# Expert weights of a routed MoE layer held in six ring places, with each block's down product inside the block

## The diff under test

The place `landing`, its loads and GpSimd's copies are gone: all six units are loaded straight into the ring, in the order 0 to 5. TensorE has a loop over experts with a loop over the expert's blocks inside. A block reads quarters 0 to 3, with the two combines of block b-1 between them, then spreads the weights, gathers for block b+1, writes the bias rows for block b+1, and does its own down product with units 4 and 5. A unit's place is still released in the last block of its expert. VectorE adds the sums of block b-1 before it clamps the gate of block b, and turns the gathered rows for b+1 after the transpose of the activations. The small arrays have other places in SBUF, the constants come in other parts, and the rows of b_down are loaded later.

```diff
-            def expert_block(b, expert, before_expert, load_next):
+            def gate_up(b, unit, count):
                 pe.wait_ge(hgT_copied, b + 1)
-                pe.wait_ge(bias_hot_ready, b + 1)
-                pe.wait_ge(gate_clamped, b)
-                pe.wait_ge(up_clamped, b)
-                bias_rows()
-                gate_up_quarter(0, expert)
-                gate_up_quarter(1, expert)
-                pe.wait_ge(act_turned, b)
-                down(before_expert)
-                pe.wait_ge(weight_hot_ready, b)
+                gate_up_quarter(0, unit, count)
+                pe.wait_ge(y_copied, b)
+                pe.wait_ge(selw_ready, b)
+                combine(0)
+                gate_up_quarter(1, unit, count)
+                pe.wait_ge(added, 2 * b)
+                combine(1)
+                gate_up_quarter(2, unit, count)
+                gate_up_quarter(3, unit, count)
+
+            def turn_and_down(b, unit, count):
+                pe.wait_ge(weight_hot_ready, b + 1)
+                pe.wait_ge(added, 2 * b + 1)
                 spread_weights()
                 pe.wait_ge(sel_ready, b + 2)
                 pe.wait_ge(hg_turned, b + 1)
                 gather(b + 1)
-                gate_up_quarter(2, expert)
-                next_expert = load_next()
-                pe.wait_ge(y_copied, b)
-                pe.wait_ge(selw_ready, b)
-                combine(0)
-                gate_up_quarter(3, expert)
-                pe.wait_ge(added, 2 * b - 1)
-                combine(1)
-                pe.reg_mov(expert_last, expert)
-                pe.reg_mov(expert_now, next_expert)
+                pe.wait_ge(bias_hot_ready, b + 2)
+                pe.wait_ge(gate_clamped, b + 1)
+                pe.wait_ge(up_clamped, b + 1)
+                bias_rows()
+                pe.wait_ge(act_turned, b + 1)
+                down(unit, count)
...
+            def expert(k, unit, count):
+                with pe.Fori(blocks_to(k - 1), blocks_to(k)) as b:
+                    gate_up(b, unit, count)
+                    turn_and_down(b, unit, count)
+            with pe.Fori(1, NE) as k:
+                expert(k, 0, lambda n: k * 16 + landed_count(n))
...
             # GpSimd
-            with pool.Fori(1, NE) as e:
...
-                    pool.wait_ge(unit_read[n], before)
-                    pool.wait_ge(landing_filled[i], filled)
-                    for piece in range(PIECES):
...
-                        pool.tensor_copy(ring[:, moe_slot[n], part], landing[i][:, part])\
-                            .then_inc(piece_moved[i], 1)
...
             # SyncE
-            with sp.Fori(2, NE - 1) as e:
...
-                expert_weights(bass.ds(this, 1), before)
-                for i in range(LANDINGS):
-                    sp.wait_ge(piece_moved[i], PIECES * e + PIECES)
-                    fill_landing(i, bass.ds(after, 1))
+            with sp.Fori(2, NE) as k:
...
+                last = blocks_to(k - 1)
                 for i in range(RING):
+                    sp.wait_ge(unit_read[i], last)
+                    expert_unit(this, 0, i)
```

More of the change, by code:

```diff
@@ L126, in const_pack @@
     late = n
-    put("before", (i[:, None] < i[None, :]).astype(np.float32))
     put("slots", np.tile(np.arange(SLOTS), (P, 1)).astype(np.float32))
     put("slot_place", ((i % SLOTS)[:, None] + 1 + SLOTS * np.arange(ROUNDS)[None, :]).astype(np.float32))
-    put("round_start", np.tile(np.repeat(-1.0 - SLOTS * np.arange(ROUNDS), NE), (P, 1)).astype(np.float32))
+    cond_at = n
     cond = np.zeros((9, NT), np.float32)
@@ L135, in const_pack, with build @@
     put("cond_hot", cond)
+    route_at = n
+    put("before", (i[:, None] < i[None, :]).astype(np.float32))
+    put("round_start", np.tile(np.repeat(-1.0 - SLOTS * np.arange(ROUNDS), NE), (P, 1)).astype(np.float32))
     put("number", i[:, None].astype(np.float32))
     put("rounds", np.tile(np.arange(1, ROUNDS) * SLOTS + 0.5, (P, 1)).astype(np.float32))
-    return np.concatenate(cols, 1), at, keep, late
-def build(nc, I, O, const_at, n_const, n_keep, n_late):
+    return np.concatenate(cols, 1), at, (keep, late, cond_at, route_at)
+def build(nc, I, O, const_at, n_const, parts):
+    n_keep, n_late, n_cond, n_route = parts
     ctx = ExitStack()
@@ L161, in build @@
         oT = sb("oT", [P, H, NT])
[L162 removed]
+        hmT_wide = sb("hmT", [P, H * NT + 64])
+        hmT = hmT_wide[:, 0:H * NT].rearrange("p (h t) -> p h t", h=H)
         region = sb("region", [P, REGION + KT * NT])
@@ L171, in const @@
                 return keep[0:rows, a:a + m]
+            if a >= n_route:
+                return route_const[0:rows, a - n_route:a - n_route + m]
+            if a >= n_cond:
+                return cond_const[0:rows, a - n_cond:a - n_cond + m]
             if a >= n_late:
@@ L261, in build @@
         mT = G.take(KT, NT)
+        HIGH = REGION + KT * NT - UNIT
         E = Area(0)
+        bias_f32 = region[:, 0:2 * FF]
         h2_tok = E.take(3, D)
+        x1_at = E.at
         accT = E.take(KT, NT)
-        fin_at = E.at
-        bias_f32 = Area(E.at + KT * NT).take(2 * FF)
+        hg_next = E.take(8, SLOTS)
+        bd_rows = Area(E.at).take(D)
         act_g = E.take(WIDE)
@@ L271, in build @@
         act_u = E.take(WIDE)
-        hg_next = E.take(8, SLOTS)
         y_rows = E.take(WIDE)
         actT = E.take(8, SLOTS)
-        hgT = E.take(8, SLOTS)
-        fin_junk = E.take(512)
-        fin_add = E.take(512)
+        pos_at = E.at
+        pos = E.take(3, ROUNDS * NE)
         sel = E.take(3, SLOTS)
[L279 to L283, removed]
@@ L301, in build @@
[L301 to L314, removed]
@@ L315, in build @@
-        assert E.at <= REGION - KT * NT
-        pos = E.take(3, ROUNDS * NE)
+        late_const = E.take(n_cond - n_late)
+        eq = E.take(3, NE)
+        assert E.at <= HIGH
+        T = Area(x1_at)
+        x1_sq = [T.take(NT) for _ in range(5)]
+        hot4 = T.take(3, TOPK, NE)
+        hot4w = T.take(3, TOPK, NE)
+        assert T.at <= x1_at + KT * NT
+        T = Area(x1_at)
+        reached = T.take(3, NE)
+        step_row = T.take(2 * NE + 1)
+        step_of = T.take(3)
+        least_row = T.take(NE)
@@ new lines, in build @@
+        least8 = T.take(8)
+        plan_row = T.take(N_LIST)
+        assert T.at <= x1_at + 5 * NT
+        T = Area(max(pos_at, front_area.at + 2 * KT * NT))
+        logits = T.take(3, NE)
+        mask = T.take(3, NE)
+        top8 = T.take(3, 8)
+        idxf = T.take(3, 8)
+        ew = T.take(3, 4)
+        esum = T.take(3)
+        shift_logits = T.take(NE)
+        b_rt = T.take(NE)
+        last_sq = T.take(NT)
+        part_logits = T.take(NT)
+        assert T.at <= pos_at + 3 * ROUNDS * NE + 3 * SLOTS
@@ new lines, in build @@
+        T = Area(HIGH)
+        shift_rows = T.take(D)
+        cond_const = T.take(n_route - n_cond)
+        oT_words = oT[:].rearrange("p h t -> p (h t)")
+        gu_bias = oT_words.bitcast(BF16)[0:3 * NE, 0:2 * FF]
+        wts = oT_words[:, FF:FF + 3 * NE].rearrange("p (j e) -> p j e", j=3)
+        begun = oT_words[:, FF + 3 * NE:FF + 3 * NE + N_LIST]
+        active = oT_words[:, FF + 3 * NE + N_LIST:FF + 3 * NE + 2 * N_LIST]
+        plan = oT_words[:, FF + 3 * NE + 2 * N_LIST:FF + 3 * NE + 2 * N_LIST + 2 + ROUNDS]
@@ new lines, in build @@
+        selwT = rstd[:]
+        w_rt = rstd[:, TS:NT].rearrange("p (k e) -> p k e", k=KT)
+        hgT = cT[:]
+        spare = hmT_wide[:].bitcast(BF16)
+        place_weight = spare[0:3 * NE, 0:2 * NT]
+        weight_hot = spare[0:3 * NE, 2 * NT:2 * NT + P]
+        wT = hmT_wide[:, 384:384 + NT]
+        split_rows = hmT_wide[:, 704:704 + 2 * NT]
+        split_f32 = split_rows[0:3 * NE, :]
+        x1_sq += [hmT_wide[:, 0:NT], hmT_wide[:, NT:2 * NT], last_sq]
+        route_const = hmT_wide[:, 704:704 + n_const - n_route]
@@ L317, in build @@
+        assert n_const - n_route <= 2 * NT
+        fin_sums = sb("fin_sums", [P, 10])
+        fin_ss, fin_rstd = fin_sums[:, 0:6], fin_sums[:, 6:9]
+        sums_word = fin_sums[0:1, 9:10]
+        top_ix = sb("top_ix", [P, 3, 8], U32)
+        least_ix = sb("least_ix", [1, 8], U32)
         y_out = h2_tok
         y_pairs = y_out.rearrange("p j (c r f) -> p j r c f", r=2, f=P)
-        gain_pairs = fin_gain.rearrange("p (c r f) -> p r c f", r=2, f=P)
-        top_ix = sb("top_ix", [P, 3, 8], U32)
@@ L421, in build @@
         bias_in = sem("bias_in")
-        landing_filled = [sem(f"landing_filled{i}") for i in range(LANDINGS)]
-        piece_moved = [sem(f"piece_moved{i}") for i in range(LANDINGS)]
+        late_in = sem("late_in")
+        bd_in = sem("bd_in")
         tables = sem("tables")
@@ L524, in build, with place, landed_count @@
             slot_of[name], landed_at[name] = s, count[s]
-        first_slot = len(units) % RING
-        moe_slot = [(first_slot + i) % RING for i in range(RING)]
-        landed_base = [count[moe_slot[i]] for i in range(RING)]
```

(159 more changed lines are left out.)

87 lines of the change are left out of this document (21 added, 66 removed).

## The computation

```python
logits = (xt @ p['w_router']).astype(F32) + p['b_router'].astype(F32)
topv, topi = lax.top_k(logits, TOP_K)            # 4 of 32 experts for each token
wts = jax.nn.softmax(topv, axis=-1)
...
gu = xb @ p['w_gu'][e] + p['b_gu'][e]            # w_gu[e]: 1024 x 2048, float32
gate = jnp.minimum(gu[:, :D_FF], SWIGLU_LIMIT)
up = jnp.clip(gu[:, D_FF:], -SWIGLU_LIMIT, SWIGLU_LIMIT)
act = (up + 1.0) * gate * jax.nn.sigmoid(SWIGLU_ALPHA * gate)
return (act @ p['w_down'][e] + p['b_down'][e]).astype(F32) * w[:, None]   # w_down[e]: 1024 x 1024
```

## Where the time went without the edit

| | |
|---|---|
| time, median of 3 | 1515.99 us (1507.21 to 1517.22) |
| profiled execution | 1517.07 us, span 1515.4 us |
| busy: TensorE, VectorE, ScalarE, GpSimd | 86%, 44%, 14%, 12% of the span |
| read from HBM | 500.48 MB |
| loads of an expert unit | 2048.0 KB each, 128 of w_gu and 64 of w_down |
| GpSimd copies out of `landing` (L2571) | x124, 1043 ns each |
| loop of VectorE over the blocks after the first | 54 rounds, begun from 530.5 to 1477.6 us |
| loop of GpSimd over the experts after the first | 31 rounds, begun from 517.6 to 1440.3 us |

### Its profile

How to read it: one execution, slowest core, us unless ns; L and a number is a source line. 1 busy time by engine, 2 the same in 40 slices (tenths; PEclk the granted TensorE clock), 3 DMA queues, 4 the chain that set the end, 5 groups by cost and what they waited for, 6 DMA issues and landing times.

```text
span 1515.4 us, 40924 instructions
## 1 busy us (share of the span) xinstructions
PE 1307.8 (86%) x16339; PEld 724.9 (48%) x16340; DVE 670.5 (44%) x1478; ACT 215.0 (14%) x485; POOL 189.1 (12%) x246
## 2 busy tenths in 40 slices
PE   6988989999999899969998896796859978869696
PEld 3455656466766554535544453343424434434343
DVE  2435557446542645434545343432414525325256
ACT  2135522312101200000000000000000000000002
POOL 2021400000101011011121111112111111111111
PEclk8999999999999799979999898998969989879798
DMA  9955992940391899699999999999999988996964
GB/s 330 322 182 181 376 393 99 383 136 1 110 361 45 330 391 418 263 423 421 422 417 425 428 424 429 429 429 429 429 423 424 427 361 343 429 428 259 426 243 177
DMA packets 66708, 506.24 MB, mean 334 GB/s; under 512 B 6688, under 2 KB 6936, under 8 KB 39812
## 3 DMA queue, kind: packets, MB, share of 16 engines
q1 hardware_dynamic: 59076, 482.30, 77.8%
q0 software_dynamic: 7584, 23.33, 4.8%
HBM read 500.48 MB, written 5.11 MB: 334 GB/s over the span
## 4 chain that ended last, share of the span: by engine, by line
PE 64%; DMA 14%; DVE 7%; issue 7%; POOL 2%; ACT 2%; SPq 2%; POOLq 0%; ACTq 0%; DVEq 0%
PE psum L580 61%; DMA ring<-in_w_gu 13%; POOL ring L2571 2%; PE psum L825 2%; ACT region L2152 1%; DVE region L2045 1%; DMA ring<-in_w_ada 1%; SPq L2631 1%; DVE rstd L1750 1%; DVE region L1355 1%; DVE small L1540 0%; PE psum L857 0%; SPq L2664 0%; SPq L2663 0%; DVE region L1500 0%
## 5 line engine op out<-in xcount | busy, mean ns | idle before, releaser
L580 PE MATMUL psum<-ring,region 128*32 128x256 f32 (+3 forms) x11392 | 728.5, 390 | 137.3 <-DMA ring<-in_w_gu 133.2
L580 PEld LDWEIGHTS psum<-ring,region 128*32 128x32 f32 (+2 forms) x11392 | 389.2, 114 | 446.3 <-DMA ring<-in_w_gu 154.6
L580 PE MATMUL psum<-region 128*32 128x256 f32 (+12 forms) x2734 | 251.2, 423 | 8.7 <-DVE region L1870 3.4
L2571 POOL COPY ring<-region 128x1024 f32<-128x1024 f32 x124 | 123.9, 1043 | 860.1 <-PE psum L580 860.1
L2023 DVE TENSOR_TENSOR region<-region,psum 128x1280 f32<-128x1280 f32 x108 | 158.4, 1467 | 116.9 <-PE psum L580 116.9
L2152 ACT ACTIVATE region<-psum 128x512 f32<-128x512 f32 (+9 forms) x175 | 79.0, 457 | 739.1 <-PE psum L580 660.9
L1896 DVE TENSOR_SCALAR region<-psum,region 128x320 f32<-128x320 f32 x55 | 30.3, 551 | 340.0 <-PE psum L580 339.8
L580 PE MATMUL psum<-region,ring 128*128 128x320 f32 x576 | 166.1, 445 | 0.1
L580 PEld LDWEIGHTS psum<-region 128*32 128x32 f32 (+6 forms) x2734 | 100.8, 138 | 133.4 <-issue 89.5
L580 PEld LDWEIGHTS psum<-region,ring 128*128 128x128 f32 x576 | 110.2, 195 | 50.3 <-issue 9.2
L2437 ACT ACTIVATE region<-region 128x256 f32<-128x256 f32 x54 | 22.5, 416 | 321.5 <-DVE region L2045 321.5
(11 more groups left out here) (353 smaller groups left out, 749.9 us busy)
## 6 DMA issues: line engine op xcount, KB each, us to landing
ring<-in_w_gu SPq DMA_DIRECT2D x128, 2048.0 KB, 11.8
ring<-in_w_down SPq DMA_DIRECT2D x33, 2048.0 KB, 10.6
region<-in_w_down SPq DMA_DIRECT2D x31, 2048.0 KB, 9.7
ring<-in_w_in SPq DMA_DIRECT2D x9, 2048.0 KB, 17.1
ring<-in_cache_k SPq DMA_DIRECT2D x64, 256.0 KB, 4.4
ring<-in_cache_v POOLq DMA_DIRECT2D x64, 256.0 KB, 5.8
ring<-in_w_ada SPq DMA_DIRECT2D x8, 2048.0 KB, 13.6
ring<-in_w_ada SPq DMA_DIRECT2D x8, 1024.0 KB, 14.6
```

The lines of the kernel that those rows point to most:

```text
L580: return pe.matmul(out, lhsT, rhs, start=start, stop=stop, skip_group_check=True)
L2571: pool.tensor_copy(ring[:, moe_slot[n], part], landing[i][:, part])\
```

## Measured

| | before | after |
|---|---|---|
| time, median | 1514.16 us (10 runs, 1507.21 to 1517.68) | 1650.3 us (10 runs, 1639.43 to 1654.63) |
| ratio to before | | 1.09, 95% interval 1.0872 to 1.0928 |
| span of the profiled execution | 1515.4 us | 1652.0 us |
| loop of VectorE over the blocks, 54 rounds, first and last begun | 530.5 and 1477.6 us | 531.3 and 1607.0 us |

The kernel became 136 us slower. Nothing of that lies ahead of the expert stage: its loop begins at 531.3 us against 530.5. The rounds take 1075.7 us against 947.1 (129 more), and from the last round's begin to the end it is 45.0 us against 37.8 (7 more).

What follows compares the result with a forecast made beforehand. The prediction took the weight loads to bound the expert stage. It added 18 holes of about 6 us, 108 us, set against shorter blocks, some 5 us for third blocks alone, and forecast 1620 us, range 1570 to 1655.

Steps and rivals of the forecast that it cites:

- The expert stage is bound by the weight loads, 29.6 us for an expert: Expert stage: weight loads set the pace, 4.9 us for a 2 MB unit and 29.6 us for an expert's six.
- Some 14 experts have two blocks, four have three, the others one: Expert stage: the count of blocks per expert, about four with three, about 14 with two, the others with one.
- four holes in the rate: Kernel before, expert stage: four stretches of about 14 us with the load queues idle, put down to experts of three blocks.
- A hole of about 6 us for each expert of two or more blocks: Last block of such experts after the change: queues empty for about 6 us, 18 times, 108 us in all.
- the 1.7 that were put down for each: Last block of an expert: TensorE's read of unit 5, then of quarter 0, taken as 1.7 us each.
- the 1 us of loop and issue: Last block of an expert: about 1 us for loop and issue, counted with the read that releases quarter 0.
- The block gets shorter where TensorE sets the pace, some 5 us: Third blocks of experts: 2.9 us between TensorE's stretches shrink, saving some 5 us for these blocks alone.
- The 2.9 us between the stretches of matmuls: TensorE in the kernel before: 2.9 us between its stretches, expected to shrink with the change.
- GpSimd's copies cost nothing while the queues are full: Unit 5's copies by GpSimd before the change: claimed to cost nothing while the load queues are full.
- The next unit needs some 2 us before it flows: Load queue once empty: the next unit claimed to need some 2 us before it flows, part of each hole.
- The strongest way to the other side: Expert stage: copies and SyncE's waits set the holes; without them about 1460 us; chance 0.03 for faster, 0.04 within 1%.

## Review

### Why the prediction was right, and where it fell short

The prediction was 1620 us (1570 to 1655), slower with a chance of 0.93. Measured were 1650.3 us, 9% slower. The direction and the mechanism (the loads run dry in each expert of two or more blocks) held. The time lost was forecast as 104 us and is 136, and the result lies only 5 us inside the range, as the terms that were missed all point one way.

The main cause: with the down product inside its own block, and unit 5 loaded straight into the ring, an expert of two or three blocks can release quarter 0 only after its unit 5, the last in flight, has landed and been read. By then the queues are empty. The trace shows it: unit 5 lands at 780.72 us, the next load is issued at 784.65, and the queues move 0 GB/s between. A two-block expert takes 36.6 us, where the loads of an expert alone take 29.4, and a three-block one 51.2. With the old order and six places, the next load was issued 3.4 us before TensorE got unit 5, and the kernel took 1527.34 us; with the new order and the seventh place put back it took 1573.17 us. So the order (with the rest of the rewrite) is the larger part, and the missing place makes it worse, since unit 5 is then what the block waits for.

Step by step:

- "The expert stage is bound by the weight loads, 29.6 us for an expert": right. One-block experts take 29.36 us in every kernel with the new order, also with 1.9 us of extra matmuls in each block.
- "Some 14 experts have two blocks, four have three, the others one", worked out from the 54 rounds and four holes in the rate: right but for one expert. The chain after shows 14, 4 and 11 between 588 and 1629 us, and one more two-block expert lies ahead of that: 15, 4 and 13, which make the 55 blocks. By its hole the queue lost 11 us from 531.3 to 588.1 us, where before it lost 4 in as long a stretch from the first round on: 7 us of the miss.
- "A hole of about 6 us for each expert of two or more blocks": the right mechanism, sized too small. Where the clock was full, the landing of unit 5 was 3.9 us ahead of the next issue: two reads of 1.93 and 1.91 us, a little more than the 1.7 that were put down for each, and almost nothing for the 1 us of loop and issue. Behind the issue come 2.2 us: six units issued from 749.17 us on had landed at 780.72, 31.55 us less 29.36. That makes 6.1 to 6.2 us, near the 6.3 of the five experts out of 14 that took 35.6 us. What was left out is TensorE's clock. In the other nine the mean granted clock of the 4 us behind the landing was 0.57 to 0.64 (after 2.95 us of idle time); in one of them the two reads took 2.7 and 2.9 us; and the nine experts took 37.2 us. The mean of all 14 was 7.28 us: 14 x 1.3 us is 18 us of the miss, of which the clock makes 9 x 1.57 = 14. With 2.4 us of matmuls put into the wait, the two-block experts took 35.6 us and the kernel 1642.41 us. The Trainium skill, page "TensorE: Matmul & The Clock Gate", section "HAM oscillation — how this bites in real kernels", tells of TensorE being throttled behind waits for DMA. The trace agrees in nine of 14 places, and in the five others the clock stayed at 1.00.
- "The block gets shorter where TensorE sets the pace, some 5 us": wrong. A third block adds 51.18 - 36.64 = 14.5 us, against 14.8 before, so 1 us for four. The 2.9 us between the stretches of matmuls in the chain before were taken for idle time; the chain only runs through the other engines there, while TensorE was busy for 97.9 of 100 us from 700 to 800 us. So that is 4 us of the miss. The three-block experts lost 21.8 us each over 29.4, where before they lost about 16: the 6 us forecast for each.
- "GpSimd's copies cost nothing while the queues are full": nothing speaks against it, though no run took the copies away and left the place. With the old order, taking both away gained nothing; it cost 13 us.
- "The next unit needs some 2 us before it flows": measured 2.2. The Trainium skill, page "DMA: Bandwidth & Descriptors", section "Anatomy of one DMA — SWDGE (gpsimd) path", states a fixed part of about 2.0 us for a load, there for loads that GpSimd issues; the trace shows 2.2 us for SyncE's queue, which agrees.
- The end of the kernel, not thought of: from the last round's begin to the end it is 45.0 us against 37.8, 7 us more. Six of them lie ahead of the end of TensorE's last read of a unit, 25.3 us after that begin against 19.2. After the change this read waits until 1628.8 us for unit 5 and then takes 3.5 us; before, it waits for no load.

The missed terms, 18 + 7 + 4 + 7 us, make 36, where 32 are missing between 104 and 136. The 4 us too many are within the rounding of these estimates; the 16 us for a hole of before, above all, have small dips in them.

The strongest way to the other side was that the copies, and SyncE's waits behind them, made the holes of before. It is out: with the old order and neither copies nor seventh place the four holes are there still, in two of them somewhat deeper, and the kernel took 1527.34 us and not 1460.

### What to carry to other kernels

In a ring fed in the order of reading, ask for each place when it is released in relation to the landing of the last unit in flight, not only how many places there are: the same six places cost 13 us with one order of reads and 77 us with the other. Where the weights are used more than once, let the last use of the first unit come before the last unit is waited for; doing the second product one block late does that. A product moved from the next block into its own looks free on TensorE, and is not where a load hangs on what is read after it.

### What the runs showed of the hardware

The same idle time of 2.95 us ahead of the read of unit 5 was followed by a granted clock of 0.63 (743.6 to 747.6 us) in one expert, and of 1.00 (780.7 to 784.6 us) in the next. What decides between them was not found. With 0.7 us of idle time in its place the clock was 1.00 in ten experts out of ten: adding 20 matmuls to every block made the kernel 8 us faster.
